# mLSTM heads with three scan steps in a head's second half, results transposed two heads later, and the last states stored before x returns

### What does this kernel compute?

```python
qk = silu(short_conv(concat([mq, mk])))            # width 3
dlog = b_i - b_j + i_j (masked);  w = exp(g - m_loc)
c_loc = einsum('bnhj,bnjhv,bnjhk->bnhvk', w, v, k)
# scan over the chunks, 8 of the latents, 2 of a prompt
c_new = a1 * c + a2 * c_loc;  n_new = a1 * n + a2 * n_loc
num = s @ v + (q @ c_prev) * w_int;  den = sum(s) + (q @ n_prev) * w_int
h = num / max(|den|, exp(-m))
hm = sigmoid(mo) * (h_forward + h_backward)
m_branch = head_norm(hm) @ w_m_up
merged = gate0 * ret_branch + gate1 * m_branch
x = x + g2 * (merged @ w_out)
```

### What was edited?

- Scan step 3 of each head moves from the head's second half to the first piece of its rest, beside the next head's first projections (or in the tail); the rest is cut anew, on VectorE in 13 pieces and on ScalarE in 16.
- The transposes of a head's normed results and their evacuations move from the next head's second half to the first half of the head after that (`T_ORDER`: `hm` of h - 2 ahead of `k` of h); those of heads 2 and 3 fall into the tail, head 3's after all its norms.
- In the second half, k's evacuation comes ahead of the gate's tanh and the silu, projection x(1,3) ahead of step 0, vo 5 ahead of step 1; on VectorE the last two pairs' `dve_m_h` of the head before move into it.
- Odd heads keep all 12 tiles of mos in the second buffer; `act_m_mos` waits for the gate of two heads back.
- SyncE stores head 3's last states before it waits for x's place to be free; x's return waits for all gates of head 3 and not for pair 3 alone.
- Head 0's lists, with the rest of retention head 3, are written out as `dve_m_a0` and `act_m_a0`.

```diff
@@ -237,7 +237,7 @@
             return wv2[:, a:b] if h % 2 == 1 and b <= 8 else wv[:, a:b]
 
         def mos_of(h, ts):
-            return mos2[:, ts] if h % 2 == 1 and ts.stop <= 8 else mos[:, ts]
+            return mos2[:, ts] if h % 2 == 1 else mos[:, ts]
 
         consts2 = tm[1][3][:, 0:256]
         ta, tb = tm[1][3][:, 256:384], tm[1][3][:, 384:512]
@@ -263,7 +263,7 @@
         hac = xflat[:, 5648:7184].rearrange("p (t n) -> p t n", t=NT)
         qmT2 = xflat[:, 0:512].bitcast(BF16)
         wv2 = xflat[:, 3072:4112].bitcast(BF16).rearrange("p (t d n) -> p t d n", t=8, d=2)
-        mos2 = xflat[:, 4112:5136].rearrange("p (t n) -> p t n", t=8)
+        mos2 = xflat[:, 4112:5648].rearrange("p (t n) -> p t n", t=NT)
         with ExitStack() as ph:
             norm_mem(3, ph)
             sa[2] = [sb("sa2_%d" % i, [128, 512], F32, ph) for i in range(2)]
@@ -351,9 +351,8 @@
             T_ORDER += old[0:1] + [('qk', h, 0), ('qk', h, 1)] + old[1:2] + [('qk', h, 2)] + old[2:3]
         T_ORDER += [('r', 3, q) for q in G3]
         for h in H4:
-            old = [('hm', h - 1, u) for u in range(2)] if h > 0 else []
-            T_ORDER += [('k', h, 0)] + old[0:1] + [('k', h, 1)] + old[1:2]
-        T_ORDER += [('hm', 3, 0), ('hm', 3, 1)]
+            T_ORDER += [('hm', h - 2, u) for u in range(2) if h > 1] + [('k', h, 0), ('k', h, 1)]
+        T_ORDER += [('hm', h, u) for h in (2, 3) for u in range(2)]
         T_NO = {k: i for i, k in enumerate(T_ORDER)}
         t_ps = sig("t_ps", T_ORDER)
         t_done = sig("t_done", T_ORDER)
@@ -831,24 +830,30 @@
 
         def pe_m_rest(e, h, at):
             if at == 0:
+                pe_m_cl(e, h, 3)
+            elif at == 1:
                 pe_m_cl(e, h, 4)
-            elif at == 1:
                 pe_m_nd(e, h, 3)
                 pe_m_nd(e, h, 4)
+            elif at == 2:
                 pe_m_cl(e, h, 5)
-            elif at == 2:
                 pe_m_nd(e, h, 5)
                 pe_m_nd(e, h, 2)
             elif at == 3:
                 pe_m_cl(e, h, 6)
+                if h > 0:
+                    pe_m_hm(e, h - 1, 0)
+            elif at == 4:
                 pe_m_nd(e, h, 6)
                 pe_m_nd(e, h, 1)
             elif at == 5:
+                pe_m_cl(e, h, 7)
                 pe_m_nd(e, h, 7)
                 pe_m_nd(e, h, 0)
             elif at == 6:
                 pe_m_sc(e, h, 2)
-                pe_m_cl(e, h, 7)
+                if h > 0:
+                    pe_m_hm(e, h - 1, 1)
             elif at == 7:
                 pe_m_cl(e, h, 8)
             elif at == 8:
@@ -880,18 +885,13 @@
             pe_m_vo(e, h, 4)
             pe_m_t(e, h, 0)
             pe_m_sc(e, h, 0)
+            pe_m_x(e, h, 1, 3)
             pe_m_cl(e, h, 0)
-            pe_m_x(e, h, 1, 3)
             pe_m_sc(e, h, 1)
+            pe_m_vo(e, h, 5)
             pe_m_cl(e, h, 1)
-            pe_m_vo(e, h, 5)
+            pe_m_t(e, h, 1)
             pe_m_cl(e, h, 2)
-            if h > 0:
-                pe_m_hm(e, h - 1, 0)
-            pe_m_t(e, h, 1)
-            pe_m_cl(e, h, 3)
-            if h > 0:
-                pe_m_hm(e, h - 1, 1)
 
         def pe_m_c(e):
             for at in range(10):
@@ -1462,86 +1462,89 @@
 
         def dve_m_rest(e, h, at):
             if at == 0:
+                dve_m_s(e, h, 3)
+            elif at == 1:
                 dve_m_s(e, h, 4)
-            elif at == 1:
-                dve_m_s(e, h, 5)
                 dve_m_den(e, h, 0)
             elif at == 2:
+                dve_m_s(e, h, 5)
+            elif at == 3:
+                dve_m_h(e, h, 0)
+                dve_m_den(e, h, 1)
                 dve_m_s(e, h, 6)
-                dve_m_h(e, h, 0)
-            elif at == 3:
-                dve_m_den(e, h, 1)
             elif at == 4:
                 dve_m_h(e, h, 1)
+            elif at == 5:
                 dve_m_den(e, h, 2)
-            elif at == 5:
+            elif at == 6:
                 dve_m_h(e, h, 2)
                 dve_m_mask(e, h, 2)
                 dve_m_den(e, h, 3)
-            elif at == 6:
+            elif at == 7:
                 dve_m_h(e, h, 3)
-            elif at == 7:
+            elif at == 8:
                 dve_m_s(e, h, 9)
-            elif at == 8:
+            elif at == 9:
                 dve_m_s(e, h, 10)
                 dve_m_den(e, h, 4)
                 dve_m_nm(e, h, 0)
                 dve_m_den(e, h, 5)
+            elif at == 10:
                 dve_m_h(e, h, 4)
+            elif at == 11:
                 dve_m_h(e, h, 5)
             else:
                 dve_m_nm(e, h, 1)
 
         def dve_m_a(e, h):
+            if h == 0:
+                dve_m_a0(e)
+                return
+            dve_m_rest(e, h - 1, 0)
+            dve_m_rest(e, h - 1, 1)
+            dve_m_rest(e, h - 1, 2)
+            dve_m_rest(e, h - 1, 3)
+            dve_m_rest(e, h - 1, 4)
+            dve_m_rest(e, h - 1, 5)
+            dve_m_rest(e, h - 1, 6)
+            dve_m_rest(e, h - 1, 7)
+            dve_m_rest(e, h - 1, 8)
+            dve_m_rest(e, h - 1, 9)
+
+        def dve_m_a0(e):
+            dve_m_conv(e, 0, 0, 0)
+            dve_ret_rest(e, 3, 0)
+            dve_m_wv(e, 0, 0)
+            dve_ret_rest(e, 3, 1)
...
         def dve_m_b(e, h):
             dve_m_conv(e, h, 0, 3)
@@ -1549,21 +1552,24 @@
                 gate_mscan(e)
                 e.memset(Cst[0][:, :, 129:130], 0.0).then_inc(*c_zero.at('c'))
                 e.memset(wv2[:, :, :, 128:130], 0.0).then_inc(*c_zero.at('w'))
+            else:
+                dve_m_rest(e, h - 1, 10)
             dve_m_mask(e, h, 0)
+            if h > 0:
+                dve_m_rest(e, h - 1, 11)
+            dve_m_s(e, h, 0)
             dve_m_wv(e, h, 4)
-            dve_m_s(e, h, 0)
             dve_m_mask(e, h, 1)
+            dve_m_conv(e, h, 1, 3)
             dve_m_s(e, h, 1)
-            dve_m_conv(e, h, 1, 3)
             dve_m_wv(e, h, 5)
+            dve_m_wcol(e, h, 1)
             dve_m_s(e, h, 2)
-            dve_m_wcol(e, h, 1)
-            if h > 0:
-                dve_m_rest(e, h - 1, 9)
-            dve_m_s(e, h, 3)
+            if h > 0:
+                dve_m_rest(e, h - 1, 12)
 
         def dve_m_c(e):
-            for at in range(10):
+            for at in range(13):
                 dve_m_rest(e, 3, at)
 
         def dve_merge(e):
@@ -1899,10 +1905,8 @@
         def act_m_mos(e, h, p):
 
             e.wait_ge(*vo_ps.after((h, p)))
-            if h > 1 and p == 0:
-                e.wait_ge(*h_gate.after((h - 2, 3)))
-            elif h > 0 and p == 4:
-                e.wait_ge(*h_gate.after((h - 1, 5)))
+            if h > 1 and p in (0, 4):
+                e.wait_ge(*h_gate.after((h - 2, 3 if p == 0 else 5)))
             elif h == 0 and p == 0:
                 e.wait_ge(*g_dve.end())
             e.activation(out=mos_of(h, slice(2 * p, 2 * p + 2)), in_=P[2][:].rearrange("p (t n) -> p t n", t=2)[:, :, 128:256], func=AF.Tanh,
@@ -1974,129 +1978,145 @@
 
         def act_m_rest(e, h, at):
             if at == 0:
+                act_m_cbf(e, h, 4)
+            elif at == 1:
                 act_m_cbf(e, h, 5)
                 act_m_nd(e, h, 3)
                 act_m_nd(e, h, 4)
-            elif at == 1:
+            elif at == 2:
                 act_m_cbf(e, h, 6)
-            elif at == 2:
+            elif at == 3:
                 act_m_nd(e, h, 5)
                 act_m_nd(e, h, 2)
+            elif at == 4:
                 act_m_h1(e, h, 0)
-            elif at == 3:
+                if h > 0:
+                    act_m_hm(e, h - 1, 0)
+            elif at == 5:
                 act_m_cbf(e, h, 7)
                 act_m_nd(e, h, 6)
                 act_m_nd(e, h, 1)
+            elif at == 6:
                 act_m_h1(e, h, 1)
-            elif at == 4:
+            elif at == 7:
+                act_m_first(e, h, 0)
                 act_m_nd(e, h, 7)
                 act_m_nd(e, h, 0)
+            elif at == 8:
                 act_m_h1(e, h, 2)
-            elif at == 5:
-                act_m_first(e, h, 0)
+            elif at == 9:
+                act_m_first(e, h, 1)
+                if h > 0:
+                    act_m_hm(e, h - 1, 1)
+            elif at == 10:
                 act_m_h1(e, h, 3)
-            elif at == 6:
-                act_m_first(e, h, 1)
-            elif at == 7:
+            elif at == 11:
                 act_m_nd(e, h, 8)
                 act_m_nd(e, h, 9)
-            elif at == 8:
+            elif at == 12:
                 act_m_nd(e, h, 10)
                 act_m_nd(e, h, 11)
                 act_m_h1(e, h, 4)
-            elif at == 9:
                 act_m_h1(e, h, 5)
-            elif at in (10, 11):
-                for t in range(4 * at - 40, 4 * at - 36):
+            else:
+                for t in range(4 * at - 52, 4 * at - 48):
                     act_m_norm(e, h, t)
-            elif at == 12:
```

(131 more changed lines are left out.)

62 lines of the change are left out of this document (29 added, 33 removed).

### Where does the old version spend its time?

The page is one execution under the profiler, slowest core; times in us unless marked ns, Lnnn a source line. Parts: engine busy times, 40 slices in busy tenths (PEclk is TensorE's granted clock), DMA queues, the critical chain, the costliest instruction groups (busy, mean ns, idle before and its releaser), DMA issues.

```text
span 1461.0 us, 21085 instructions; the slowest of 8 cores (1456.0 to 1461.0 us)
## 1 busy us (share of the span) xinstructions
PE 1227.8 (84%) x7009; PEld 623.4 (43%) x7009; DVE 586.3 (40%) x1297; ACT 523.8 (36%) x1046; POOL 96.7 (7%) x133
## 2 busy tenths in 40 slices
...
DMA packets 20891, 105.64 MB, mean 72 GB/s; under 512 B 2098, under 2 KB 8498, under 8 KB 13234
## 3 DMA queue, kind: packets, MB, share of 16 engines
...
## 4 chain that ended last, share of the span: by engine, by line
PE 67%; DVE 11%; ACT 7%; issue 7%; DMA 6%; POOL 1%; DVEq 1%; ACTq 0%; SPq 0%; another core or an unknown queue 0%; POOLq 0%
PE P L513 15%; PE P L519 15%; PE P L539 13%; PE P L916 5%; PE P L932 3%; PE P L569 3%; DMA sb_adas<-w_ada 2%; PE P L764 2%; PE P L556 2%; DMA o_sc<-sb_m_Cpr 2%; PE P L935 1%; PE P L950 1%; DVE sb_acc L1015 1%; ACT sb_xT L1776 1%; DMA sb_adal<-w_ada 1%
## 5 line engine op out<-in xcount | busy, mean ns | idle before, releaser
L513 PE MATMUL P<-sb_uT,sb_ring 128*128 128x512 bf16 x1056 | 254.2, 384 | 16.1 <-ACT sb_uT L1648 15.3
L519 PE MATMUL P<-sb_uT,sb_ring 128*128 128x512 bf16 x1056 | 250.4, 380 | 0.0
L1056 DVE TENSOR_TENSOR sb_hT<-sb_sa,P 128x512 bf16<-128x512 f32 x132 | 90.8, 688 | 360.8 <-PE P L519 334.9
L539 PE MATMUL P<-sb_hT,sb_ring 128*128 128x512 bf16 x1056 | 229.4, 379 | 0.0
L1676 ACT ACTIVATE sb_sa<-P 128x512 f32<-128x512 f32 x132 | 78.5, 596 | 335.2 <-PE P L513 335.2
L513 PEld LDWEIGHTS P<-sb_uT,sb_ring 128*128 128x128 bf16 x1056 | 103.2, 99 | 142.8 <-issue 24.3
L519 PEld LDWEIGHTS P<-sb_uT,sb_ring 128*128 128x128 bf16 x1056 | 103.7, 98 | 126.1 <-issue 2.5
L539 PEld LDWEIGHTS P<-sb_hT,sb_ring 128*128 128x128 bf16 x1056 | 103.0, 98 | 125.0 <-issue 2.3
L1630 ACT ACTIVATE sb_sq<-sb_xT 128x512 f32<-128x512 f32 x96 | 57.4, 623 | 167.8 <-DVE sb_xT L1063 71.8
L569 PE MATMUL P<-sb_ring,sb_uT 128*128 128x512 bf16 x384 | 91.6, 385 | 0.4 <-DMA sb_ring<-w_rB 0.4
L1063 DVE SCALAR_TENSOR_TENSOR sb_xT<-P,sb_modG,sb_xT 128x512 f32<-128x512 f32 x48 | 36.1, 751 | 138.3 <-PE P L539 138.3
...
## 6 DMA issues: line engine op xcount, KB each, us to landing
...
```

The lines of the kernel that those rows point to most:

```text
L513: ins = e.matmul(out=P[pi][:], lhsT=v[:, kc, 0, q * 128:(q + 1) * 128], rhs=uT[:, kc, g_slice(g)], start=(kc == 0), stop=(kc == 7))
L519: ins = e.matmul(out=P[pi + 1][:], lhsT=v[:, kc, 1, q * 128:(q + 1) * 128], rhs=uT[:, kc, g_slice(g)], start=(kc == 0), stop=(kc == 7))
L539: ins = e.matmul(out=P[4 + k % 2][:], lhsT=v[:, f, :], rhs=hT[n][f][:, g_slice(g)], start=(f == 0), stop=(f == 21))
L1056: e.tensor_tensor(out=hT[n][2 * i + q][:, g_slice(g)], in0=sa[n][k % 2][:], in1=P[2 * (k % 2) + 1][:], op=ALU.mult).then_inc(*h_ready[n].a ...
```

### How long did it take before?

| what | value |
|---|---|
| median of 3 runs | 1465.2 us (1464.14 to 1467.0) |
| the profiled execution, its own time | 1462.57 us |
| its span, slowest core | 1461.0 us (cores 1456.0 to 1461.0) |
| TensorE busy | 1227.8 us, 84% |
| VectorE busy | 586.3 us, 40% |
| ScalarE busy | 523.8 us, 36% |
| GpSimd busy | 96.7 us, 7% |
| granted TensorE clock, mean of the span | 0.946 |
| mLSTM heads and tail | about 614 to 882 us |

### What did the forecast say?

No engine was taken to bound the mLSTM stage, a chain of waits among three. Savings of 22.0 + 18.3 + 2.4 - 5.6 = 37.1 us took 1462.6 to 1425.5, plus 2.6 for the median: 1428 us, range 1415 to 1445.

### Faster or slower?

Run time went down by 1.8%.

| what | before | after |
|---|---|---|
| median | 1465.24 us | 1438.89 us (4 runs, 1438.72 to 1439.43) |
| ratio | | 0.982, 95% interval [0.9803, 0.9837] |
| profiled execution | 1462.57 us | 1438.93 us, span 1437.4 on core 2 |

The change makes the kernel 26.3 us faster. The forecast was 37.1 us and 1428 us: the side is right, the time lies inside the range, and 10.8 us of the gain are missing. The profile of after was taken on core 2, that of before on core 0.

The account below looks back on a forecast made before the run.

Parts of the forecast that it names:

- (a): Ahead of the merge: storing the last states before x's return removes the stall there, 22.0 us saved.
- (b): Second half of heads 1 to 3: reordered lists remove TensorE's waits, 8.6 us saved each, 1.65 us back.
- The 1.65 us: Opening of the next head: ScalarE's first window comes 4.3 us after TensorE's start instead of 2.65, a loss.
- disputed clock term: Second half: 1.0 us added for hops and slow clock; a denser order earning full clock would make the sum 3 us lower.
- (c): First half of a head: the new lists give 1.1 us back in heads 2 and 3, 0.5 in head 1.
- the walk: The prediction's stepping through the new engine lists with head 2's measured lengths, to find waits and times.
- (d): Head 0's second half: a filled wait, scan step 3 leaving and an earlier conv, 2.4 us saved.
- (e): Tail after head 3: added scan step and evacuations give 5.6 us back: 3.1 to h0, 1.2 to h4, 1.3 at the end.
- (f): Second mos buffer, new T order, head 0's written-out lists and the single Sigmoid table load: no added cost, 0.
- Given back: Rival: heads don't shorten, as a fourth scan step lengthens the first half's VectorE and ScalarE chain; 1446 us, chance 0.17.
- Stall stays: Rival: another condition of the merge's gate comes as late as the last stores; 15.1 us saved, 1450 us, chance 0.02.
- Slower: Rival: VectorE's first-half waits behind h0 grow the half by over 13.2 us a head; 1473 us at 16, chance 0.02.

Follow-up runs that it names:

- the first experiment: The kernel before, with only SyncE's store of head 3's last states moved ahead of its waits for x's return; median 1442.3 us beside 1462.2, ratio 0.9862.
- the third experiment: The changed kernel with ScalarE's output-gate tanh for tile pairs 0 and 1 (heads 1 to 3) back ahead of the state's cast; 1439.84 us, no ratio.
- the second experiment: The changed kernel with x's return issued ahead of head 3's last stores again; median 1458.2 us beside 1462.2 for before, ratio 0.9974.

### Why was the prediction right or wrong?

**(a) Right.** The one SyncE line is worth 20.2 us by times and 21.8 in the profiled cores' traces, forecast 22.0, and what was late next was what the prediction named, the last evacuation. x's return beside the merge cost nothing. A window of after, the 22 us from the merge's start (same columns as the earlier trace rows):

```profile
882.00:904.00 22.00, 20.94 (x89) 8.98 (x90) 8.18 (x12) 2.39 (x4) 0.61 (x1) 0.93 0.94 287
```

With the DMA engines at 0.94 TensorE is busy 20.94 of 22 us. From its first L932 to L950 the merge takes 142.04 us (882.01 to 1024.05) and 141.81 in the first experiment, against 143.30 before. Those 1.3 to 1.5 us are mostly a difference between cores: over all eight the merge takes 141.83 to 143.30 us before (six of them under 142.5) and 141.66 to 142.04 in after. With x beside it the merge is not longer, and a gain beyond that spread is not shown. L1591, the first to need x, doesn't wait for it.

**(b) Right.** Second half on ScalarE: 12.9 + 1.0 + 4.3 = 18.2 us forecast, 18.19 measured. TensorE reaches the next head 14.2 us after the 512-column L1890 (13.9), and the longest wait left is vo 5's for wv, 2.74 us, with vo 5 then at half clock, 3.57 us, as the prediction had it (another, of 1.90 us, is for VectorE's mask). Two small misses cancel in head 2: 14.2 for 13.9, and ScalarE's first window of the next head comes 3.99 us after TensorE's start, for 4.3. The 1.65 us charged in each of three heads shows as 1.3 at the openings of heads 2 and 3 (3.94 and 3.99 us, before 2.65) and as 0.3 at head 1's (1.92 us, before 1.60).

The disputed clock term is read from two cores of after, windows of the same head on each (core 0, then core 2; PEclk is the third number from the end):

```profile
724.00:780.00 56.00, 34.48 (x272) 23.37 (x270) 35.79 (x110) 33.11 (x88) 4.28 (x6) 0.94 0.19 38
```

```profile
728.00:784.00 56.00, 38.42 (x272) 25.07 (x270) 35.80 (x110) 33.01 (x88) 4.28 (x6) 0.82 0.17 29
```

```profile
720.74 1.33 PE L763 MATMUL P<-sb_uT,sb_ring 128*128 128x343 bf16 x8
...
775.71 1.33 PE L763 MATMUL P<-sb_uT,sb_ring 128*128 128x343 bf16 x8
```

Core 0 runs the head at a clock of 0.94 in 54.97 us (the last two rows are its TensorE), core 2 at 0.82 in 55.00; for head 1 it is 52.33 and 52.74. The lists and the work are the same, the granted clock is not, and the period follows by 0.4 us at most. From opening to opening on all eight cores, head 2 has clocks of 0.81 to 0.94 and periods of 54.93 to 55.34 us, in no order with the clock; in head 1 the four cores at 0.87 take 52.30 to 52.34 us and the four at 0.84 take 52.74 to 52.99. The Trainium skill, TensorE: Matmul & The Clock Gate, Part 1, ties the clock to how busy TensorE has been; by that alone the denser order was to earn the full clock and 3 us. Core 2 stayed at 0.82 and core 0 got 0.94: the denser order did not bring the full clock, and between the levels that were granted the period moves by 0.7 us a head at most, not by 1.0. What the full clock would give is not shown, as vo 5 is slow on both cores: 3.57 us on core 2, 3.26 on core 0. The 1.0 in the sum, for hops and clock, was needed: TensorE reaches the next head 14.2 us after the 512-column L1890 on core 2 and 13.9 on core 0, where the sum without it has 12.9.

**(c) Wrong in size, and the largest error.** The step that failed is "1.1 us back in heads 2 and 3, 0.5 in head 1". The first half grew by 4.0, 4.06 and 4.02 us in heads 1, 2 and 3; each core compared with itself, it is 4.1 to 4.4 in head 1, 3.8 to 4.4 in head 2 and 3.4 to 4.0 in head 3. So the largest miss is head 1, 3.5 us, and the walk's reason for sparing it, that it has no older results, does not hold: those evacuations add nothing that shows. Part of it the walk did not see: the chain of scan step, Cbf and numerators is one step longer, every window projection on ScalarE stands behind one of its Cbf, and the first stretch, which carries the added step, grew by 2.03 us (2.2 and 2.6 in heads 1 and 3); that the longer chain makes it is argued from the order of the lists. Part of it was seen and priced too low: step 6 behind h0, with Cbf 7 at 13.5 us by the walk and at 15.5 in the trace, where ScalarE waits 2.25 us for it. The walk's own two waits, 2 and 1.5 us at h0 and h1, measured 0.75 and 1.51; the missing time was not in them but in ScalarE's list behind Cbf. The walk also had no wait of wv for the tanh, which the trace has twice; the third experiment shows that this omission cost nothing in head 2, at most 0.8 us in head 1, and nothing in sum. How the 4.06 us split between the longer scan and step 6 is argued from the stretches, not shown. Step 6 put back ahead of h0, step 3 put back into the second half, and head 3's step 3 ahead of its norms were not tried.

**(d) Right.** Head 0's second half saved 2.3 us, forecast 2.4.

**(e) Wrong in size.** The tail lost 10.4 us where 5.6 was forecast. Step 4 came at 841.41, 6.2 us after head 3's second half (4.75); it waits 3.11 us for L801, behind a gate projection that starts only 2.3 us into the tail. h0 came 14.4 us after the second half (11.7), h0 to h4 took 21.3 us (19.3), and from nm 1 to the end it took 4.6 (4.75, right). The terms that failed are the 3.1 us up to h0 and the 1.2 from h0 to h4: the sum names no sigmoid of the gate projections, and three of them sit between the numerators' copies and h1 in ScalarE's list. Moved behind h1, they give 4.1 us back and the tail comes to 42.6: this term is shown. That 42.6 is so near the forecast 42.0 is in part luck, as step 4 is still 1.35 us late in that run (6.1 us) and the way from it to h0 is that much shorter than the walk's.

**(f) Right**: the page's busy times agree to within 2.5 us for VectorE and ScalarE, and no new table load stands in the tail.

```profile
PE 1235.3 (86%) x7009; PEld 625.0 (43%) x7009; DVE 587.1 (41%) x1297; ACT 521.3 (36%) x1046; POOL 96.6 (7%) x133
```

TensorE's count is the same too: the work has only been moved. Its busy time is 7.5 us longer; what makes that stays open.

**The sum.** The list parts, (b) to (e), were to give 18.3 + 2.4 - 5.6 = 15.1 us; the second experiment measures 3.8 for them. That the time lies inside the range all the same is owed to (a), which is most of the gain.

Of the rivals, *Given back* is the nearest, and half true: the heads did shorten, by 10.8 us instead of 18.3, and its reason, one more step in the chain through VectorE and ScalarE, fits what the first half shows. *Stall stays* and *Slower* did not happen: the merge waits for no DMA, and the first half grew by 4.1 us, not by 13.2.
